# Attention of sixteen heads: the scores of a pair in two phases of a slot instead of three

## The edit

All wide pairs but those of the differential layer take a new plan, `TWICE`: tile 3 in part 0, tiles 2, 0 and 1 in part 1, and no scores in part 2. The scores of tile 1 (256 columns) go to `STATB` for one head and to `OUT` for the other. TensorE waits for the evacuation of the previous output before it writes scores there, and for the maxima of the next pair before it writes output. The order of the transposes and of the projection's blocks in the parts stays.

```diff
+TWICE = dict(WIDE, phases=[[(3, 0)], [(2, 0), (0, 3 * P), (1, T)], []], tiles=[slice(3, 4), slice(0, 3), None])
...
-    plan = dict(NARROW if narrow else WIDE, narrow=narrow, sparse=stage.startswith("mix") and not early)
+    plan = dict(NARROW if narrow else WIDE if stage == "diff" else TWICE, narrow=narrow, sparse=stage.startswith("mix") and not early)
...
+        THIRD_S = [STATB, OUT]
...
+        def score_at(x, at, w):
+
+            return THIRD_S[x][:, at - T:at - T + w] if at >= T else PAIR_S[x][:, at:at + w]
...
-                    nc.vector.tensor_tensor_reduce(BIASED2[kind(stage)][x][:, to:to + w], PAIR_S[x][:, at:at + w],
+                    nc.vector.tensor_tensor_reduce(BIASED2[kind(stage)][x][:, to:to + w], score_at(x, at, w),
...
                 part = plan["phases"][ph]
+                if p > 1 and any(at >= T for _, at in part):
+                    pe.wait_ge(o_ready, OUTB[stage] + p - 1)
...
-                        mm = nc.tensor.matmul(PAIR_S[x][:, at:at + w], job["q"][:, P * i:P * (i + 1)],
+                        mm = nc.tensor.matmul(score_at(x, at, w), job["q"][:, P * i:P * (i + 1)],
...
                 if p:
                     pe.wait_ge(o_ready, OUTB[stage] + p)
+                if p + 1 < NP and not PLAN[stage, p + 1]["narrow"]:
+                    pe.wait_ge(s_biased, NT * (JOB[stage] + 2 * p + 4))
```

More of the change, by code:

```diff
@@ L2193, in pair_scores @@
                             rows = slice(HD * x, HD * (x + 1))
-                            mm = nc.tensor.matmul(PAIR_S[x][:, at:at + w], decay_q[rows, P * i:P * (i + 1)],
+                            mm = nc.tensor.matmul(score_at(x, at, w), decay_q[rows, P * i:P * (i + 1)],
                                                   decay_k[rows, p, 0:w], start=False, stop=True)
                         else:
-                            mm = nc.tensor.matmul(PAIR_S[x][:, at:at + w], ident_r[:, :], pen[:, off(i):off(i + 1)],
+                            mm = nc.tensor.matmul(score_at(x, at, w), ident_r[:, :], pen[:, off(i):off(i + 1)],
                                                   start=False, stop=True)
```

## The computation

```python
for i in range(S // Q_BLOCK):                      # four blocks of 128 queries
    q0 = i * Q_BLOCK
    k_end = q0 + Q_BLOCK
    decay = c[:, :, q0:k_end, None] - c[:, :, None, :k_end]
    logits = jnp.einsum('bqhd,bkhd->bhqk', q[:, q0:k_end], k[:, :k_end]) + decay
    logits = jnp.where(dist >= 0, logits, NEG_INF)
    p = jax.nn.softmax(logits, axis=-1)
    outs.append(jnp.einsum('bhqk,bkhd->bqhd', p, v[:, :k_end]))
```

## The kernel as it stood

| | before |
|---|---|
| median of 3 runs | 3217.35 us (3217.3 to 3218.54) |
| span of the profiled execution | 3216.7 us |
| its own time | one execution like the three timed, between 3217.3 and 3218.54 us |
| PE busy | 3158.3 us (98%) |
| PEld busy | 2537.6 us (79%) |
| DVE busy | 1744.4 us (54%) |
| ACT busy | 1160.1 us (36%) |
| POOL busy | 534.5 us (17%) |
| chain of waits: PE / DVE / issue / ACT / POOL | 86 / 7 / 3 / 3 / 1% |

### One profiled run, no edit

The page is one execution under the profiler, slowest core; times in us unless marked ns, Lnnn a source line. Parts: engine busy times, 40 slices in busy tenths (PEclk is TensorE's granted clock), DMA queues, the critical chain, the costliest instruction groups (busy, mean ns, idle before and its releaser), DMA issues.

```text
span 3216.7 us, 42242 instructions
## 1 busy us (share of the span) xinstructions
PE 3158.3 (98%) x14778; PEld 2537.6 (79%) x14778; DVE 1744.4 (54%) x2707; ACT 1160.1 (36%) x1880; POOL 534.5 (17%) x482
## 2 busy tenths in 40 slices
PE   8999999999999999999999999999999999999998
PEld 6888876788888888776888878668888886778887
DVE  4434477543445434585543453557656546586474
ACT  4323246322223222354322232644324335443242
POOL 0000336200020000265100030231000422310004
PEclk9999999999999999999999999999999999999999
DMA  4355331333333333321333323112333231223332
GB/s 122 97 143 148 95 108 36 89 97 93 98 98 93 104 91 106 80 60 47 94 104 90 108 76 118 47 55 77 107 88 102 66 103 40 60 72 104 92 96 81
DMA packets 528363, 288.01 MB, mean 90 GB/s; under 512 B 13603, under 2 KB 520198, under 8 KB 528256
## 3 DMA queue, kind: packets, MB, share of 16 engines
q1 hardware_dynamic: 523648, 273.32, 29.4%
q0 software_dynamic: 4608, 13.30, 1.4%
HBM read 284.30 MB, written 10.02 MB: 91 GB/s over the span
## 4 chain that ended last, share of the span: by engine, by line
PE 86%; DVE 7%; issue 3%; ACT 3%; POOL 1%; DMA 0%; DVEq 0%; ACTq 0%; POOLq 0%
PE bank L1905 66%; PE bank L1918 5%; PE bank L2075 3%; PE bank L2185 2%; PE bank L1935 2%; PE bank L2227 2%; PE bank L2250 1%; PE bank L2011 1%; PE bank L1964 1%; DVE w_lo L1293 1%; ACT w_hi L817 1%; PE bank L1983 1%; DVE scaled_g L1399 0%; DVE tap_g L1488 0%; DVE norm_t L1383 0%
## 5 line engine op out<-in xcount | busy, mean ns | idle before, releaser
L817 ACT ACTIVATE w_hi<-w_raw 128x1024 fp32r<-128x1024 f32 (+2 forms) x477 | 534.0, 1119 | 1419.3 <-PE bank L1905 718.8
L1905 PE MATMUL bank<-h_hi,w_hi 128*128 128x512 f32 x2420 | 949.2, 392 | 7.4 <-DVE h_lo L1323 3.7
L1905 PE MATMUL bank<-h_hi,w_lo 128*128 128x512 f32 x2420 | 942.4, 389 | 0.0
L1905 PE MATMUL bank<-h_lo,w_hi 128*128 128x512 f32 x2408 | 937.7, 389 | 0.0
L1293 DVE TENSOR_TENSOR w_lo<-w_raw,w_hi 128x1024 fp32r<-128x1024 f32 (+1 forms) x445 | 616.0, 1385 | 526.1 <-ACT w_hi L817 526.1
L1905 PEld LDWEIGHTS bank<-h_hi,w_hi 128*128 128x128 f32 x2420 | 453.7, 187 | 115.1 <-issue 14.7
L1905 PEld LDWEIGHTS bank<-h_hi,w_lo 128*128 128x128 f32 x2420 | 453.8, 188 | 95.9
L1905 PEld LDWEIGHTS bank<-h_lo,w_hi 128*128 128x128 f32 x2408 | 451.7, 188 | 95.5 <-issue 1.9
L1905 PE MATMUL bank<-act_hi,w_hi 128*128 128x512 f32 x924 | 360.3, 390 | 0.0
L1905 PE MATMUL bank<-act_lo,w_hi 128*128 128x512 f32 x924 | 360.0, 390 | 0.0
L1905 PE MATMUL bank<-act_hi,w_lo 128*128 128x512 f32 x924 | 359.9, 390 | 0.0
(11 more groups left out here) (333 smaller groups left out, 4160.8 us busy)
## 6 DMA issues: line engine op xcount, KB each, us to landing
w_raw<-in_ffn_w_gate_dram SPq DMA_DIRECT2D x88, 512.0 KB, 3.8
w_raw<-in_ffn_w_up_dram SPq DMA_DIRECT2D x88, 512.0 KB, 3.8
w_raw<-in_ffn_w_down_dram SPq DMA_DIRECT2D x64, 704.0 KB, 4.6
w_raw<-in_ffn_w_in_dram SPq DMA_DIRECT2D x88, 512.0 KB, 3.8
w_raw<-in_ffn_w_out_dram SPq DMA_DIRECT2D x32, 704.0 KB, 4.7
w_raw<-in_w_in_dram SPq DMA_DIRECT2D x34, 512.0 KB, 3.8
w_raw<-in_a_w_qkv_dram SPq DMA_DIRECT2D x24, 512.0 KB, 3.8
w_raw<-in_w_out_dram SPq DMA_DIRECT2D x16, 512.0 KB, 3.8
```

The lines of the kernel that those rows point to most:

```text
L817: nc.scalar.activation(split_home(c)[0][:, 0:nk, 0:cols], raw[c % 2][:, 0:nk, 0:cols], ACT.Copy).then_inc(hi_ready, 1)
L1905: mm = nc.tensor.matmul(result(c)[0:cols, :], w[:, k, 0:cols], x[k], start=(k == 0 and n == 0), stop=(k == nk - 1 and n == 2))
```

## Timing with the edit

Run time went up by 0.79%.

| | before | after |
|---|---|---|
| median | 3217.32 us (3217.26 to 3218.54) | 3241.98 us (3241.57 to 3243.9) |
| ratio | | 1.0079 (95% interval 1.0067 to 1.0091) |
| span of the profiled execution | 3216.7 us | 3239.8 us |
| PE busy | 3158.3 us | 3157.9 us |

The account below looks back on a forecast made before the run. The prediction took TensorE to bound the kernel, already waiting briefly for other engines inside the pair slots. Its terms, 4.9 + 7.2 + 4.4 = 16.5 us slower with nothing absorbing them, gave 3233.5 us as likeliest, range 3221 to 3241 us.

Parts of the forecast that it names:

- the right side: Whole kernel: slower by over 0.2%, given a chance of 0.80; within 0.2% had 0.13, faster by over 0.2% 0.07.
- the forecast's reading: Pair slots: the 256-column tile's work now runs ahead of scalings and copies that TensorE awaits, 16.5 us in all.
- The term for what stands later in the mixed layers: Two later slots per mixed layer: ScalarE or VectorE has two more operations before an awaited copy; 1.1 us each, 4.4 us.
- The forgetting layer: Seven slots: two more VectorE maxima ahead of the copies of transposed probabilities, about 0.7 us each, 4.9 us.
- The switch saved: TensorE: one switch from matrix-product blocks to score matmuls goes, some 0.3 us a slot, swallowed by the wait for VectorE.
- GpSimd in the mixed layers: Heads 8 to 11: next slot's first transposes need six scalings, not four; 1.8 us later, two pairs per layer, 7.2 us.
- The way to the faster side: Awaited engines have more slack, copies and scalings hide, 16 slots each give 0.35 us back: 3211.8 us; no separate chance.

## Review

### Why the forecast had the right side and too small a size

**The main cause.** The change lengthens the kernel by 24.7 us because the maxima, exponentials and scalings of the 256-column tile were moved ahead of copies and scalings that TensorE waits for. With TensorE's part of the change kept (the tile's scores in the second of a slot's three parts, in the other two banks) and the other engines' order as before, the kernel took 3220.0 us instead of 3241.98; the kernel before took 3217.13 beside it. This was the forecast's reading, and it holds; the forecast put it at 16.5 us. The Trainium skill, Perfetto Trace Analysis, section "Tensor Engine Instruction (MATMUL, LD_WEIGHTS)", says that ScalarE, VectorE and GpSimd work strictly first in, first out; the traces agree: the VectorE copies come after all six maxima, 0.73 us later in a slot of the forgetting layer.

**What failed.** Two steps. The term for what stands later in the mixed layers was mis-sized: two slots a layer at 1.1 us, 4.4 us in all, where three slots paid and the two layers lost 7.1 us. And each wait was priced as its own length, while two of the slots also ran in part at the lower clock, 3.1 us more. A third, smaller miss is in the forgetting layer, 5.9 us in place of 4.9.

**The forgetting layer, forecast 4.9 us.** The step was that VectorE's copies already set the second half of the last transposes, and two more maxima ahead of them cost 0.7 us in each of seven slots. Measured: 14.21 to 14.93 us a slot, 0.72 us, in most of them. With the new plan in this layer alone the kernel took 6.2 us more. Of the 1.0 us that the forecast lacked, some 0.6 lie at the first pair, where TensorE's wait for the projected queries grew from 0.93 to 1.57 us, a wait that was left out of the sum, and 0.3 in the slot of pair 6 (pairs numbered from 0), which grew from 13.52 to 14.55 us.

**The switch saved, forecast as swallowed.** Right: with the old order kept and only the scores moved, a slot of the forgetting layer took 14.22 us against 14.21. It is visible in one place, the slot of the last windowed pair, which has no transposes in its last part: 11.99 to 11.58 us, 0.41 us where 0.3 had been estimated.

**GpSimd in the mixed layers, forecast 1.8 us in four slots, 7.2 us.** The step was that one signal now covers six scalings where the next transposes need four. Right in kind and size: with GpSimd's order alone put back, the two slots gave 1.81 and 1.82 us in the layer where the clock was the same; four such slots are 7.3 us.

**What else stands later in the mixed layers, forecast 4.4 us.** Mis-sized. The forecast had two slots a layer at 1.1 us, an estimate carried over from the forgetting layer. There are three. Once GpSimd's order is put back, 1.08 us remain in the slot of pair 4, 1.30 in that of pair 5, and that of pair 6 took 1.59 us more than before.

- Pair 4: only 0.40 us is a wait of the matmuls with the values for ScalarE's copies. The larger part is 0.86 us more waiting for GpSimd (0.66 us before, 1.52 with its order put back). Its scalings begin 9.70 us after the start of the slot before, against 9.07, because the reciprocals that they need stand behind all six maxima; and TensorE comes 0.41 us earlier, so that the switch saved in the slot before is lost again here. Less 0.18 us of busy time, that makes 1.08. The forecast had no such term.
- Pair 5: the matmuls with the values wait 1.58 us for ScalarE's copies behind six exponentials.
- Pair 6: the transposes wait 1.65 us for VectorE. In the slots of the forgetting layer VectorE is busy with a weight part while TensorE computes the scores, so the scores' later arrival costs nothing; here it is idle, waits for the scores of all three tiles (3.54 us, before 2.78), and pays both the later start and the two maxima.

Less the 0.41 us saved, a layer has 1.08 + 1.30 + 1.59 - 0.41 = 3.56 us, two layers 7.1 us in place of 4.4.

**The clock, not in the forecast.** The slots of pairs 4 and 5 of the first mixed layer had a granted clock of 0.90 and took 1.56 and 1.55 us more than the same slots of the second, at 1.00: 3.1 us. The kernel before had 1.00 in all four. How much of this the change brings in every execution is not shown, for stretches of much the same cost come and go where no wait is new. The 26 us from 455 to 481 had a granted clock of 0.93 before and 1.00 after, and the first matmul with the values of the first mixed layer came 1.8 us earlier after; the 10 us behind the last such matmuls of that layer had 1.00 before and 0.83 after, 1.66 us more to the second mixed layer. With the new plan in the forgetting layer alone, where the mixed layers are those of before, these 10 us had 0.83 too.

The sum by the runs is 7.3 + 7.1 + 3.1 + 5.9 (the forgetting layer of the profiled execution) = 23.4 us against the 23.1 us between the two spans; what lies outside the three layers cancels to -0.3. The forecast had 16.5 us; of the 6.9 us missing, 2.7 are what else stands later in the mixed layers, 3.1 the clock and 1.0 the forgetting layer. (16.5 us on the 3217.35 us of the kernel before give 3233.9, not the 3233.5 that was written.) The way to the faster side, slack on the awaited engines, was closed: GpSimd, ScalarE and VectorE each end a wait of TensorE in the trace after.

### What to carry to other kernels

When work moves from one part of a slot to an earlier one, list on every engine what it now stands ahead of, and look for copies and scalings there that the bound engine waits for; one signal after a longer batch delays its first reader by the whole batch. Price each slot by its own trace: the same two maxima cost 0.7 us a slot where VectorE was busy anyway and 1.6 us where it had been waiting for input. A saving on an engine that waits right behind it is worth nothing: 14.22 us a slot against 14.21 here.

### What the runs showed of the hardware

Behind new waits of one to two microseconds, TensorE ran in some executions at a lower clock, which cost time beside the waits. In the kernel after, in the first mixed layer, this is PE just after its 1.85 us wait for GpSimd:

```profile
537.29 0.92 PE L1924 MATMUL bank<-o_high,w_hi 128*128 128x512 f32 x2
538.01 0.63 PE L1924 MATMUL bank<-o_high,w_lo 128*128 128x512 f32 x1
...
543.80 0.70 PE L1924 MATMUL bank<-o_high,w_hi 128*128 128x512 f32 x2
544.34 0.40 PE L1924 MATMUL bank<-o_high,w_lo 128*128 128x512 f32 x1
```

The same matmul took 0.63 us and, some microseconds later, 0.40 us; the clock was low after the wait and came back. In the slot before, the fall came about a microsecond after a wait of 2.16 us: 512-column matmuls that had started 0.23 us apart started 0.43 us apart from 520.58 us on. The second mixed layer has a wait of the same length (1.86 us) in the same slot at a clock of 1.00, and one of 2.16 us in the slot before, also at 1.00, so whether it falls is not decided by the wait's length alone; with ScalarE's order changed both mixed layers had 0.90 or less in these slots. The forgetting layer, with a wait of some 1 us in each of its slots, had 1.00 in the slots shown. These runs do not say what decides it. The Trainium skill, TensorE: Matmul & The Clock Gate, Part 1, describes an idle state at 1.2 GHz and a busy one at 2.4 GHz, chosen by how busy TensorE has recently been; the traces agree as far as both levels appear, and the lower one behind waits; but it also comes and goes where no wait is new (0.83 behind the first mixed layer with the new plan in the forgetting layer alone, 1.00 before).
